# Halo queries of two heads in one attention unit, turned by plain transposes

## The chip, the cores and the metric

The kernel runs on the 8 cores of one Trainium2 chip. Each core computes its own 256 of 2048 tokens and shares nothing with the others while it runs. The metric is the device time of the slowest core, in microseconds.

## The reference, cut to what matters

Two layers. Layer 0 is differential attention with 4 heads beside a pooling branch; layer 1 is sliding-window attention. The change lies in layer 0's attention:

```python
s = jnp.einsum('bqhcd,bkhcd->bhcqk', qi, k).astype(jnp.float32) * scale   # c = 2 components
mask = key_chunk[None, :] <= q_chunk[:, None]                              # chunks of 64 tokens
p = jax.nn.softmax(jnp.where(mask[None, None, None], s, -jnp.inf), axis=-1)
a = p[:, :, 0] - lam * p[:, :, 1]
o = jnp.einsum('bhqk,bkhd->bqhd', a.astype(v.dtype), v)
```

Every head has two components of 64 dimensions, each with a softmax of its own, and the weights of the second are taken off those of the first. Layer 1 looks back one chunk, so every core also needs layer 0 for the 64 tokens ahead of its own: the halo.

## The kernel before, in words

Four stages follow each other, each with a program for every engine: `input_projection` (L157 on), `attention_and_pooling` (L914 on), `layer0_output` and `layer1`. Queries, keys, values and gates of the first go through DRAM tensors `d[...]`; all DMAs are issued by SyncE, in one queue.

**Units.** The attention works through units, each up to 128 query rows against all 2048 keys. Before, a head has three: `"halo"`, `0` and `1` (its own 256 queries in two halves), so there are 12. In a main unit the 128 rows are 128 queries, and both components are computed apart (`parts(u)` is 2). In a halo unit the rows are 64 queries in their first component and the same 64 in their second; DRAM rows of zeros beside them make one accumulation over both components' keys give each row its own score (L1221 to L1224). That has one part.

**Chunks (slots).** A unit's keys go in four chunks of 512 (`NCH`; the last of a halo has 256). For a chunk and a part TensorE makes the scores in one of four banks, as high and low float parts in two matmuls (L1227, L1231) or four for a halo. VectorE takes the row maximum (`maxima`, L1129), ScalarE the exponential and its sum (`exponentials`, L1066). After the last chunk VectorE puts the maxima of all chunks on one level (`shifts`, L1139 to L1144), ScalarE turns that into factors (L1074), and VectorE makes one weight per row, part and chunk (`weights`, L1153 to L1161), with lambda in it.

**Joining.** GpSimd scales the second part's exponentials by these weights (L1039), and for the last chunk also the first part's (L1045) and adds the two (L1050). For the other three chunks VectorE scales the first part and adds the second in one operation (`join`, L1170). A halo unit has no joins: GpSimd scales its four chunks (L1039), and the two halves of its rows are added when they are turned.

**Turning and values.** TensorE turns each tile of 128 keys: by a transpose (L1252), or for a halo by a matmul with `c.fold`, two stacked 64 x 64 identities, which adds the component rows (L1250). ScalarE copies the result to `wt` (L1079), and TensorE multiplies it with the values, 16 tiles of 128 keys a head (`values`, L1271). `wt` has 64 + 256 + 64 columns, the halo of an even head at the left, of an odd one at the right.

**Order.** Each engine has a fixed order. TensorE in the slot of unit u and chunk n: turn chunk n of unit u-2, score the next chunk, and where `values_at` says so two tiles of values. Values of head h go over eight slots from the last slot of unit 3h+4 on; for the last head all of them come after the last transposes. VectorE in unit u: maxima of chunk 0, weights of u-1, other maxima, shifts of u, joins of u-1. ScalarE in a slot: exponentials, then the copy for unit u-2. GpSimd starts on a unit when its weights are ready.

**Around it.** At the end of the projection SyncE loads the keys of head 0, then halo queries of pair 0 (`load_halo_queries`, L121), queries of head 0 (L129), more keys, and so on (L503 to L518). The first score waits for halo and queries together. After the attention, ScalarE splits early weights of the output projection (L1116), VectorE their rests (L1194), and TensorE's first product of `layer0_output` (L1545) waits for the last of them.

## Time and profile before

| what | value |
|---|---|
| device time, 3 runs | 571.46, 573.51, 576.50 us, median 573.51 |
| profiled execution, its own time | 570.63 us |
| its span on core 2, the slowest | 568.8 us (cores 560.5 to 568.8) |
| mean granted TensorE clock of core 2 | 0.957 |
| PE busy | 503.6 us, 89% of the span |
| DVE, ACT, POOL busy | 348.6, 285.0, 174.3 us |
| attention stage, first score to last value product | 281.1 to 407.0 us |

PE is TensorE, PEld its weight loads, DVE VectorE, ACT ScalarE, POOL GpSimd, SP SyncE. The span runs from the first to the last instruction of a core. Busy time of PE counts pipelined matmuls with their whole length, so the distance between two starts is the better price of a matmul. A row of a timeline has start and length in us, line, operation, output and inputs, count, and in brackets the idle time before it with what ended it; rows with a count above one are merged. A row of the windows has the stretch, its length, the busy time (and instructions) of PE, PEld, DVE, ACT and POOL, the granted clock, the share of the DMA engines and GB/s.

### The profile page before, as it was taken

What the parts mean: (1) busy time and instruction counts of PE and PEld (TensorE: products, weight loads), DVE (VectorE), ACT (ScalarE), POOL (GpSimd) and SP (SyncE); (2) the same over time, 40 slices, a digit from 0 to 9 for tenths busy, and PEclk for the clock granted to TensorE, in tenths of its full rate; (3) what the DMA queues carried; (4) which work ended last, traced back from release to release, by engine and by line L of the source; (5) the groups of instructions that cost most, each with busy time, mean ns of one, the idle gap of its engine ahead of it and who ended that gap; (6) DMA issues with size and microseconds to landing.
All of it is one profiled execution on the core that took longest, in us unless ns stands there. A gap on an engine that the chain in (4) does not pass through costs nothing.

```text
span 568.8 us, 8384 instructions; the slowest of 8 cores (560.5 to 568.8 us)
## 1 busy us (share of the span) xinstructions
PE 503.6 (89%) x2992; PEld 439.6 (77%) x2992; DVE 348.6 (61%) x674; ACT 285.0 (50%) x674; POOL 174.3 (31%) x204
## 2 busy tenths in 40 slices
PE   3806999999999999999897999997988989898895
PEld 2806989999898998998875777775775778797774
DVE  3337826638475756541189676765564699768763
ACT  4433434434333444431286868686634554476742
POOL 0413611305142413340035434345011035742101
PEclk9966999999999999999899999998999989799898
DMA  7632698536457463358999527201753237752131
GB/s 210 224 117 89 197 299 265 182 99 197 138 202 245 135 212 121 93 158 175 205 229 279 121 66 158 72 3 47 222 174 136 75 110 213 208 162 93 55 112 74
DMA packets 51675, 87.77 MB, mean 154 GB/s; under 512 B 7794, under 2 KB 30450, under 8 KB 51634
## 3 DMA queue, kind: packets, MB, share of 16 engines
q1 hardware_dynamic: 51634, 87.24, 52.6%
q8 instruction: 24, 0.39, 0.3%
q14 instruction: 17, 0.14, 0.1%
HBM read 68.28 MB, written 16.52 MB: 149 GB/s over the span
## 4 chain that ended last, share of the span: by engine, by line
PE 65%; DVE 15%; ACT 6%; DMA 6%; issue 3%; POOL 3%; SPq 1%; ACTq 0%; DVEq 0%
PE bank L900 36%; PE bank L1271 5%; PE bank L1227 3%; DMA in_xt<-in_xt 2%; DVE stock L1873 2%; DVE heads L1886 2%; DMA in_w_raw<-in_w_in 2%; PE bank L1231 2%; PE bank L1250 2%; DMA stock<-q_lo 2%; DVE da_neg_max L1129 2%; PE bank L1545 1%; DVE da_first L1170 1%; PE bank L1547 1%; PE bank L1546 1%
## 5 line engine op out<-in xcount | busy, mean ns | idle before, releaser
L687 POOL TENSOR_TENSOR in_stage<-in_direct,in_rotated 128x256 f32<-128x256 f32 (+1 forms) x36 | 36.0, 999 | 144.7 <-DVE in_rotated L785 137.9
L900 PE MATMUL bank<-in_hn_lo,stock 128*128 128x256 f32 x256 | 73.1, 285 | 0.0
L900 PE MATMUL bank<-in_hn_hi,stock 128*128 128x256 f32 x256 | 49.9, 292 | 18.2 <-DVE in_u L721 18.2
L599 ACT ACTIVATE in_rounded<-in_stage 128x256 fp32r<-128x256 f32 (+1 forms) x36 | 15.2, 422 | 100.4 <-POOL in_stage L687 91.9
L1129 DVE TENSOR_REDUCE da_neg_max<-bank 128x1 f32<-128x512 f32 (+1 forms) x96 | 50.8, 574 | 19.8 <-PE bank L1224 11.1
L900 PEld LDWEIGHTS bank<-in_hn_hi,stock 128*128 128x128 f32 x256 | 41.8, 197 | 18.5 <-issue 18.4
L900 PE MATMUL bank<-stock,in_hn_lo 128*128 128x512 f32 x128 | 50.6, 396 | 0.0
L900 PEld LDWEIGHTS bank<-in_hn_lo,stock 128*128 128x128 f32 x256 | 49.3, 193 | 0.1
L900 PE MATMUL bank<-second_home,stock 128*128 128x256 f32 x256 | 47.6, 282 | 0.0
L1066 ACT ACTIVATE da_first<-bank,da_neg_max 128x512 f32<-128x512 f32 (+2 forms) x56 | 34.3, 619 | 24.9 <-DVE da_neg_max L1129 24.6
L106 PE MATMUL bank<-hn_hi,stock 128*128 128x256 f32 (+1 forms) x144 | 43.8, 304 | 3.0 <-DVE hn_lo L1503 1.6
L107 PE MATMUL bank<-hn_lo,stock 128*128 128x256 f32 (+1 forms) x144 | 42.8, 297 | 0.0
L108 PE MATMUL bank<-hn_hi,stock 128*128 128x256 f32 (+1 forms) x144 | 42.7, 296 | 0.0
L900 PE MATMUL bank<-in_hn_hi,in_w_hi 128*128 128x320 f32 (+1 forms) x96 | 31.2, 325 | 11.5 <-DVE in_hn_lo L706 9.9
L900 PEld LDWEIGHTS bank<-second_home,stock 128*128 128x128 f32 x256 | 40.1, 188 | 0.0
L900 PE MATMUL bank<-stock,in_hn_hi 128*128 128x512 f32 x128 | 40.1, 394 | 0.0
L900 PE MATMUL bank<-stock,second_home 128*128 128x512 f32 x128 | 39.9, 393 | 0.0
L1039 POOL TENSOR_SCALAR da_second<-da_second,da_weight 128x512 f32<-128x512 f32 (+2 forms) x40 | 25.6, 660 | 42.5 <-DVE da_weight L1161 42.5
L528 DVE TENSOR_TENSOR in_w_lo<-in_w_raw,in_w_hi 128x1024 fp32r<-128x1024 f32 (+1 forms) x13 | 14.9, 1143 | 31.5 <-ACT in_w_hi L540 31.4
L706 DVE SCALAR_TENSOR_TENSOR in_hn_lo<-in_xt,in_gain,second_home 128x256 fp32r<-128x256 f32 x32 | 20.9, 694 | 20.2 <-ACT second_home L551 19.8
L106 PEld LDWEIGHTS bank<-hn_hi,stock 128*128 128x128 f32 x144 | 29.3, 203 | 4.2 <-DVE stock L1873 1.7
L1227 PE MATMUL bank<-stock 128*128 128x512 f32 (+1 forms) x64 | 29.1, 454 | 3.8 <-ACT da_first L1066 3.8
(260 smaller groups left out, 1415.3 us busy)
## 6 DMA issues: line engine op xcount, KB each, us to landing
in_w_raw<-in_w_in SPq DMA_DIRECT2D x23, 512.0 KB, 4.5
raw<-in_w_in SPq DMA_DIRECT2D x18, 512.0 KB, 4.4
stock<-k SPq DMA_DIRECT2D x32, 256.0 KB, 9.5
in_xt<-in_xt SPq DMA_DIRECT2D x28, 256.0 KB, 4.0
in_x_rows<-in_x_rows SPq DMA_DIRECT2D x12, 512.0 KB, 5.6
k<-in_rounded SPq DMA_DIRECT2D x32, 128.0 KB, 3.9
k<-in_stage SPq DMA_DIRECT2D x32, 128.0 KB, 3.9
v<-in_stage SPq DMA_DIRECT2D x16, 256.0 KB, 4.2
```

Source lines behind the costliest of these rows:

```text
L106: pe.matmul(bank, c.w_hi[:, r, cols], c.hn1_hi[:, k, tok], start=(k == 0), stop=False)
L107: pe.matmul(bank, c.w_hi[:, r, cols], c.hn1_lo[:, k, tok], start=False, stop=False)
L108: last = pe.matmul(bank, c.w_lo[:, r, cols], c.hn1_hi[:, k, tok], start=False, stop=(k == KT - 1))
L599: act.activation(rounded[r % ROUNDS][:, 0:n], stage[i % STAGES][:, 0:n].bitcast(F32), ACT.Copy).then_inc(rounded_ready, 1)
L687: pool.tensor_tensor(stage[i % STAGES][:, 0:n].bitcast(F32), direct[r % 2][:, 0:n], rotated[r % 2][:, 0:n], ALU.add).then_inc(roped, 1)
L706: lo = dve.scalar_tensor_tensor(hn_lo[buf][:, k], chunk_tile(n)[:, j], gain[:, k:k + 1], hn_hi[buf][:, k].bitcast(F32), ALU.mult, ALU.subt ...
L900: mm = pe.matmul(bank, still, moving, start=(k == 0 and n_pass == 0), stop=(k == KT - 1 and n_pass == 2))
L1039: last = pool.tensor_scalar(block_of, block_of, weight[u % 2][:, m, span:span + 1], 1.0, ALU.mult, ALU.mult)
L1066: e = act.activation(probs(u, m)[:, at:at + keys], s_bank[s % 4][:, inside:inside + keys], ACT.Exp, bias=neg_max[u % 2][:, m, span:span + ...
L1129: top = dve.tensor_reduce(neg_max[u % 2][:, m, span:span + 1], s_bank[s % 4][:, inside:inside + keys], AX.X, ALU.max, negate=True)
L1227: pe.matmul(bank, q_hi[:, 2 * h + m, q], k_stack[r][:, m, at:at + keys], start=True, stop=False)
L1271: mm = pe.matmul(o_bank[h % 2][:, seen.start - cols.start:seen.stop - cols.start], v[h % 2][:, k], wt[:, k, seen], start=(k == 0), stop=(k ...
```

## The change

The halo queries of heads a and a+1 become one unit: rows 0 to 63 are the halo of head a, rows 64 to 127 that of head a+1, and its two parts are the two components, as in every other unit. So there are 10 units, in the order (a, 0), (a, 1), (a, halo), (a+1, 0), (a+1, 1) for a = 0 and 2, and all of them have two parts, joins and plain transposes. In DRAM and SBUF a component's halo queries stand as [head a | 64 zeros | head a+1]; four matmuls over the keys of both heads, with the window of 128 columns moved by 64, fill a score bank. `c.fold` and `c.lam_halo` go. The copy to `wt` writes both halo columns of a tile at once. Values go in runs of 3, 3, 3, 3, 2 and 2 tiles over six slots from chunk 1 of the second unit after a head's last. On SyncE's queue halo queries come behind the queries and keys they stood ahead of, the keys of heads 2 and 3 are loaded ahead of the values of head 2, and the first score waits for the queries of head 0 alone. The diff, cut to its core:

```diff
-            sp.dma_start(halo[half * HD:(half + 1) * HD, heads].rearrange("p h m q -> p (h m q)").bitcast(F32),
-                         d[name][:, heads].rearrange("p h m q -> p (h m q)")).then_inc(c.q_loaded[2 * pair], 16)
+            sp.dma_start(halo[half * HD:(half + 1) * HD, pair].rearrange("p m q -> p (m q)").bitcast(F32),
+                         d[name][:, pair].rearrange("p m q -> p (m q)")).then_inc(c.q_loaded[2 * pair + 1], 16)
...
-                    load_halo_queries(sp, c, d, 0)
                     load_queries(sp, c, d, 0)
                     load_keys(sp, c, d, 1, 1)
+                    load_halo_queries(sp, c, d, 0)
                 if i == first_tail + 2:
                     load_queries(sp, c, d, 1)
-                    load_halo_queries(sp, c, d, 1)
...
                     load_queries(sp, c, d, 3)
+                    load_halo_queries(sp, c, d, 1)
...
-    units = [(h, kind) for h in range(HEADS) for kind in kinds]
+    units = [unit for a in range(0, HEADS, 2) for unit in ((a, 0), (a, 1), (a, "halo"), (a + 1, 0), (a + 1, 1))]
+    UNITS, PARTS = len(units), 2
...
-    TURNED, LAG, TOGETHER = PER + 1, PER + 3, 2
-    values_at = {(PER * h + TURNED + n // NCH, n % NCH): (h, TOGETHER * (n - NCH + 1))
-                 for h in range(HEADS) for n in range(NCH - 1, NCH - 1 + TILES // TOGETHER)}
+    last_unit = [units.index((h, "halo") if h % 2 == 0 else (h, 1)) for h in range(HEADS)]
+    TURNED, LAG = 2, 3
+    RUNS = (3, 3, 3, 3, 2, 2)
+    values_at = {(last_unit[h] + TURNED + (n + 1) // NCH, (n + 1) % NCH): (h, sum(RUNS[:n]), sum(RUNS[:n + 1]))
+                 for h in range(HEADS) for n in range(len(RUNS))}
...
-                sp.wait_ge(scores, score_base[PER * (g - 1)])
+                sp.wait_ge(scores, score_base[last_unit[g - 2] + 1])
                 for half in range(KEY_HALVES):
                     load_keys(sp, c, d, g, half)
+            for g in range(2, HEADS):
                 sp.wait_ge(output, g - 1)
                 load_values(sp, c, d, g)
...
-                if n == 0 and u >= 2 and parts(u) == 2 and parts(u - 2) == 2:
-                    act.wait_ge(joined, (NCH - 1) * (mains.index(u - 2) + 1))
-                    act.wait_ge(last_joined, mains.index(u - 2) + 1)
+                if n == 0 and u >= 2:
+                    act.wait_ge(joined, (NCH - 1) * (u - 1))
+                    act.wait_ge(last_joined, u - 1)
...
-                if parts(u) == 2:
-                    dve.wait_ge(scaled, NCH * u + n + 1)
...
+                dve.wait_ge(scaled, NCH * u + n + 1)
...
                     if kind == "halo":
-                        pe.matmul(bank, halo_hi[:, h, 0], k_stack[r][:, 0, at:at + keys], start=True, stop=False)
-                        pe.matmul(bank, halo_lo[:, h, 0], k_stack[r][:, 0, at:at + keys], start=False, stop=False)
-                        pe.matmul(bank, halo_hi[:, h, 1], k_stack[r][:, 1, at:at + keys], start=False, stop=False)
-                        mm = pe.matmul(bank, halo_lo[:, h, 1], k_stack[r][:, 1, at:at + keys], start=False, stop=True)
+                        for r in range(2):
+                            pe.matmul(bank, halo_hi[:, h // 2, m, r * HALO:r * HALO + P], k_stack[r][:, m, at:at + keys], start=(r == 0), stop=False)
+                            mm = pe.matmul(bank, halo_lo[:, h // 2, m, r * HALO:r * HALO + P], k_stack[r][:, m, at:at + keys], start=False, stop=(r == 1))
...
-                    if parts(u) == 1:
-                        tr = pe.matmul(t_bank[n % 2][:, k * HALO:(k + 1) * HALO], tile, c.fold[:], start=True, stop=True)
-                    else:
-                        tr = pe.transpose(t_bank[n % 2][:, k * P:(k + 1) * P], tile, c.ident[:])
+                    tr = pe.transpose(t_bank[n % 2][:, k * P:(k + 1) * P], tile, c.ident[:])
```

## Rows read from the trace of the kernel before

**Rows 1.** Windows, core 2: stretch, length, busy time of each engine, clock.

```profile
281.00:283.00 2.00, 1.94 (x5) 1.56 (x6) 0.00 (x0) 0.63 (x1) 0.00 (x0) 0.55 1.02 220
...
283.00:284.60 1.60, 1.60 (x6) 1.22 (x5) 0.69 (x1) 0.78 (x2) 0.00 (x0) 0.50 1.02 223
...
308.20:336.40 28.20, 25.48 (x135) 19.78 (x135) 20.54 (x54) 20.62 (x65) 14.02 (x23) 1.00 0.45 109
```

**Rows 2.** Chain of waits, 255 to 440 us: start, length, what.

```profile
270.79 10.22 DMA stock<-q_lo
...
342.64 0.44 PE bank L1252 x4
...
346.28 1.08 PE bank L1271 x4
...
347.36 0.84 PE bank L1250 x8
```

**Rows 3.** Timeline of TensorE: start, length, line, operation, idle before and releaser.

```profile
281.06 0.69 PE L1221 MATMUL bank<-stock 128*128 128x512 f32 x1 [1.76 <-DMA stock<-q_lo]
...
313.07 0.50 PE L1227 MATMUL bank<-stock 128*128 128x512 f32 x1 [1.98 <-ACT da_first L1066]
...
336.06 0.28 PE L1224 MATMUL bank<-stock 128*128 128x256 f32 x1
...
341.23 0.50 PE L1227 MATMUL bank<-stock 128*128 128x512 f32 x1 [0.74 <-ACT da_first L1066]
...
348.00 0.48 PE L1227 MATMUL bank<-stock 128*128 128x512 f32 x1
...
349.01 1.24 PE L1271 MATMUL bank<-da_wt,second_home 128*128 128x320 f32 x4
```

**Rows 4.** Timeline of VectorE, 278 to 385 us.

```profile
300.15 0.90 DVE L1139 TENSOR_TENSOR da_visible_max<-da_neg_max,hidden 128x10 f32<-128x10 f32 x1
...
307.89 3.63 DVE L1170 SCALAR_TENSOR_TENSOR da_first<-da_first,da_weight,da_second 128x512 f32<-128x512 f32 x3
...
337.61 2.07 DVE L1170 SCALAR_TENSOR_TENSOR da_first<-da_first,da_weight,da_second 128x512 f32<-128x512 f32 x3
...
341.39 3.73 DVE L1129 TENSOR_REDUCE da_neg_max<-bank 128x1 f32<-128x512 f32 x8
...
345.15 0.17 DVE L1139 TENSOR_TENSOR da_visible_max<-da_neg_max,hidden 128x10 f32<-128x10 f32 x1
...
348.33 0.17 DVE L1153 CUSTOM_DVE_ANT_0 da_part<-da_factor,da_sums 128x5 f32<-128x5 f32 x1 [1.31 <-ACT da_factor L1074]
...
349.24 1.28 DVE L1129 TENSOR_REDUCE da_neg_max<-bank 128x1 f32<-128x512 f32 x2
...
382.80 1.42 DVE L1129 TENSOR_REDUCE da_neg_max<-bank 128x1 f32<-128x256 f32 x4 [1.71 <-PE bank L1231]
```

**Rows 5.** Timeline of GpSimd, 278 to 393 us.

```profile
296.31 2.83 POOL L1039 TENSOR_SCALAR da_second<-da_second,da_weight 128x512 f32<-128x512 f32 x5 [4.62 <-DVE da_weight L1161]
...
300.02 1.01 POOL L1050 TENSOR_TENSOR da_first<-da_first,da_second 128x384 f32<-128x384 f32 x1
...
313.43 2.48 POOL L1039 TENSOR_SCALAR da_first<-da_first,da_weight 128x512 f32<-128x512 f32 x4 [2.45 <-DVE da_weight L1161]
...
336.01 1.28 POOL L1050 TENSOR_TENSOR da_first<-da_first,da_second 128x512 f32<-128x512 f32 x1
...
387.80 5.54 POOL L1039 TENSOR_SCALAR da_second<-da_second,da_weight 128x512 f32<-128x512 f32 x5 [5.51 <-DVE da_weight L1161]
```

**Rows 6.** The page's DMA issues: KB each, median us to landing.

```profile
stock<-k SPq DMA_DIRECT2D x32, 256.0 KB, 9.5
```

**Rows 7.** Timeline of all engines after the last unit, 396 to 407 us.

```profile
396.61 10.36 PE L1271 MATMUL bank<-da_wt,second_home 128*128 128x320 f32 x32
...
403.31 1.22 DVE L1194 TENSOR_TENSOR stock<-raw,stock 128x1024 fp32r<-128x1024 f32 x1
...
406.73 0.47 PE L1545 MATMUL bank<-stock,hn_hi 128*128 128x512 f32 x1
```

More of the change, by code:

```diff
@@ L954, in n_spans, with weight_tiles @@
         return NCH if units[u][1] == "halo" else NCH + 1
-    def weight_columns(u):
-        h, kind = units[u]
-        if kind == "halo":
-            return slice(0, HALO) if h % 2 == 0 else slice(QN, QN + HALO)
-        return slice(HALO + kind * P, HALO + (kind + 1) * P)
+    def weight_tiles(wt, u, tiles):
+        if units[u][1] == "halo":
+            return wt[:, tiles].rearrange("p k (b t) -> p k b t", t=HALO)[:, :, 0:6:5]
+        at = HALO + units[u][1] * P
+        return wt[:, tiles, at:at + P].rearrange("p k (b t) -> p k b t", t=HALO)
     def head_columns(h):
         return slice(0, QN) if h % 2 == 0 else slice(HALO, HALO + QN)
-    score_base = [NCH * sum(parts(v) for v in range(u)) for u in range(UNITS + 1)]
-    mains = [u for u in range(UNITS) if parts(u) == 2]
+    score_base = [NCH * PARTS * u for u in range(UNITS + 1)]
     with ExitStack() as ctx:
@@ L1123, in maxima @@
             def maxima(u, n):
[L1124 to L1125 removed]
+                for m in range(PARTS):
+                    s = score_base[u] + PARTS * n + m
                     dve.wait_ge(scores, s + 1)
@@ L1165, in join @@
             def join(u, n):
[L1166 to L1171 removed]
+                dve.wait_ge(scaled, NCH * u + n + 1)
+                for span, at, keys in spans(u, n):
+                    to, other = probs(u, 0)[:, at:at + keys], probs(u, 1)[:, at:at + keys]
+                    both = dve.scalar_tensor_tensor(to, to, weight[u % 2][:, 0, span:span + 1], other, ALU.mult, ALU.add)
+                both.then_inc(joined, 1)
             for u in range(UNITS + 1):
@@ L1295, in run_tensor @@
                         values(*values_at[u, n])
-            for k in range(TOGETHER, TILES, TOGETHER):
-                values(HEADS - 1, k)
+            for n in range(NCH):
+                if (UNITS + 2, n) in values_at:
+                    values(*values_at[UNITS + 2, n])
         c.early_weights, c.early_y, c.heads_taken = (w_ready, EARLY), (y_lo_ready, 1), (taken, HEADS)
```

118 lines of the change are left out of this document (47 added, 71 removed).

## The prediction

> **What bounds the kernel now.** I read the windows first, to see which stretch the change touches and how full each engine is there. A head of the attention in steady state takes 28.2 us; TensorE is busy 25.5 us of them, VectorE 20.5, ScalarE 20.6, GpSimd 14.0 [rows 1]. So TensorE bounds it, but other engines are near enough to take over. The chain of waits says the same: from 318 to 364 us it is nearly all TensorE in pieces like those of [rows 2], broken at one place in each head, where VectorE shifts, joins and takes the next maxima. The timeline of TensorE shows that place as a hole: the halo's last score starts at 336.06, and the score that needs the next unit's first exponential starts at 341.23 [rows 3]. I call it the handover: last score to that score, 5.05 us after the end of the former, with the work of two slots inside.
>
> **Prices on TensorE** [rows 2, 3]. A chunk of scores (four 512-column matmuls) 1.01 us (348.00 to 349.01). Four plain transposes 0.35 to 0.44; I take 0.35, since the next score follows so soon. Four folds 0.81 to 0.84, because each is two recorded matmuls. Value products of two tiles 1.08, so 0.54 a tile and 8.2 a head (the last two tiles are narrower).
>
> **Part 1, folds become transposes.** Per pair of heads 28 folds (5.9 us) give way to 14 transposes (1.3 us). Twice that is 9.2 us of TensorE, all in slots that TensorE bounds before: a gain of up to 9.2 if nothing else takes over.
>
> **Part 2, the halo unit has two components.** Score matmuls stay 32 per pair (a halo slot now takes 2 x 0.97 = 1.94 us, once instead of twice). Maxima and exponentials stay eight chunks per pair. ScalarE copies 4 chunks of 512 columns instead of 8 of 256; its last copies and sums fall by about 1 us per pair, off the path. New on VectorE: three joins per pair, 2.0 us together (the three at 337.61) [rows 4], against one set of shifts and weights saved (0.5 + 0.9 us less the small operations kept). GpSimd runs four scalings, one more scaling and an addition in place of eight scalings. None is large; what counts is where they stand.
>
> **Part 3, every unit is now alike, and each has a loop through GpSimd.** From one unit's weights to the next: GpSimd scales and adds 4.7 us (296.31 to 301.03) for a first query half, 0.4 more for a second, 3.7 for a halo [rows 5] (2.48 for four scalings, and an estimated 0.5 and 0.7 for the scaling and the addition of 256 columns, half the width of the 1.28 at 336.01). VectorE meanwhile takes eight maxima, 3.73 to 3.85 us. Its next step, a tensor_tensor on the shift, took 0.90 us where GpSimd was adding, and ended as the addition ended; the one at 345.15 took 0.17 [rows 4, 5]. So while GpSimd adds, it waits. Then 0.35, joins 2.0, two maxima 1.2, weights 0.9 (348.33 to 349.24). The loop is 4.7 + 0.1 + 0.35 + 2.0 + 1.2 + 0.9 = 9.3 us, 9.8 for a second half; after a halo GpSimd is done first and VectorE's own work makes 8.4. The Trainium skill, SBUF — State Buffer, section SBUF: two separate sides, has the port pair that VectorE and GpSimd share as an exclusive lock for a whole instruction, on VectorE's side for operations with two SBUF inputs; the 0.90 us at 300.15 agrees. Without any such wait every pitch would be 8.4 and the sum 2.3 us lower.
> Two waits are new. ScalarE's first exponential of every unit u waits for the joins and GpSimd's addition of u-2, with its copies queued behind it; both end before the maxima that it needs anyway, so nothing. TensorE's halo transposes wait for joins instead of scalings; the score behind them is what the handover in part 4 prices.
>
> **Part 4, ten units laid end to end** (units 0 to 9; a handover of a main unit is 5.05 + 1.0 for its longer last maxima = 6.05, of the new halo 5.45).
> Start: TensorE's projection ends near 279.3, the first score waits for q_lo until 281.06, after 1.76 us idle; that query took 10.22 us from issue to landing [rows 2, 3]. The halo loads (four of 128 KB) no longer stand ahead of that query; at the 220 GB/s of that stretch [rows 1] 0.5 MB is 2.3 us, more than the wait. I take 279.5, bounded by 279.3, where TensorE comes free, and 281.1, as now. The clock was 0.55 just after that idle [rows 1], the lower level; after hardly any wait I take the upper.
> Unit 0: maxima from 280.4, done 285.3; shifts, two maxima, ScalarE's last exponentials, weights: 288.0 (the row at 348.33 has a wait of 1.31 for ScalarE [rows 4]; here it has no copies to do, so I take 0.2).
> Weights of units 1, 2, 3: 297.3, 307.1, 315.5 by the pitches 9.3, 9.8, 8.4. TensorE has 5 to 9 us to do in each and is not the bound.
> Unit 4 on, the values of head 0 come in: six slots of 1.36 plus 8.2 is 16.4 us, longer than VectorE's loop over the same slots. From 314.9 the last score of unit 5 ends 15.0 later, 329.9; handover 335.9; six slots of units 6 and 7 (two main, three halo of 2.29, one half) 11.0 plus 8.2, to the last score of the halo 353.7; handover 359.2; unit 8 one pitch of 8.4, 367.6; unit 9 four more pieces, 4.0, and maxima, 372.6. In the trace those maxima end at 384.2 (382.80 + 1.42) and GpSimd starts the last unit at 387.80 [rows 4, 5]. That is **-11.6**.
> The same prices applied to a head of before give about 1.2 us too little in 28.2, lost in matmuls paced by single exponentials. VectorE's pitches cover most such places; I add back **+2.0**.
>
> **Part 5, the tail.** The chain after the last weights, GpSimd's 5.54 us and what follows it [rows 5], stays. Then 32 matmuls of values, all 16 tiles, take 10.36 us [rows 7]. Now 6 tiles go before the last transposes, in time in which TensorE idles, leaving 10: 3.2 us less at 0.54 a tile, 4.1 at the pace of those 32. But the next product needs VectorE's early weights, whose last subtraction ends at 403.31 + 1.22 = 404.53, and that hangs on ScalarE's copies after GpSimd's addition, not on the values. Products start at 406.73 [rows 7]. So at most **-2.2** comes through. The query, halo and key loads moved on SyncE's queue (pair 1's halo now behind values and two queries) are needed some 20 and 50 us after their issue; if that cover went, each would cost up to those 10.2 us from issue to landing. The keys of head 2 had three units to land in and have two, about 18 us, against 9.5 [rows 6]. SyncE waits for unit 4's scores ahead of the values of head 2, but those scores come before head 0's values end, which it waited for before. Constants, the zero rows in DRAM and the smaller buffers I cost at nothing: VectorE and the queue have slack in the projection.
>
> **Sum:** -11.6 + 2.0 - 2.2 = -11.8. The profiled run took 570.63 us (span 568.8), 2.9 under the median of 573.51. So 558.8 beside the profiled run, 561.7 beside the median; I say 561.
>
> **Rivals.** *The clock.* In units 1 to 3 and 8 TensorE works 5 us in 9 and has holes of about 2 us. For: a hole of 1.76 us was followed by a clock of 0.55 and 0.50 [rows 1], the 1.2 GHz level, where two matmuls' time buys one; those 3.6 us cost 1.7 us of work. Against: 1.98 us idle before 313.07 [rows 3] left the mean of that head at 1.00 [rows 1]. Five falls, half of each hidden, give back 4 to 5 us: 566. The Trainium skill, TensorE: Matmul & The Clock Gate, section Part 4: PE-mode transpose, says that transposes do not count as activity as matmuls do; folds become transposes, so this rule speaks against the change, and no row here tests it alone.
> *The port takes all of the gain.* Joins starting inside GpSimd's scalings, not its last addition, took 3.63 for three instead of 2.07, and GpSimd's five scalings 5.54 instead of 2.83 [rows 4, 5]. If that cost about 1.2 us a unit in nine, the 11.8 is gone: 572.
> *The port makes it slower.* If each unit's joins fall among the scalings in full, the pitch is 9.8 + 2.7 for GpSimd plus part of the joins' 1.1, some 12.8 us; nine of them from 288.0 reach 403 instead of 387.8: +15, less the tail, 586. The point from which it is slower is a mean pitch of (387.8 - 288.0) / 9 = 11.1 us from weights to weights. Against it: VectorE has 3.9 us of maxima, which need no second input, between weights and joins, so joins meet the addition alone.
> *More than forecast.* If a tensor_tensor slips in ahead of the addition (4 x 1.0 us) and the 2.0 isn't needed: 555.
> *The change does not do what it says*: the counts of matmuls leave no such way, except that a pair's halo tiles still must be turned, which is counted.
>
> **Chances.** Forecast 0.58 (own range 557 to 565), clock 0.14 (566), more 0.08 (555), port eats it 0.11 (572), port slower 0.09 (586). About 1% is what can be told from no change. Faster by over 1% is 0.58 + 0.14 + 0.08 = 0.80, within 1% 0.11, slower 0.09. The unknown costs run from -2.3 to 0 at the start, -4.2 to 0 in the tail, 0 to +5 in clock. Leaving out most of the port cases, the range is 554 to 568.
>
> **What would show it.** Right: no fold matmuls, 28 transposes at 0.35 to 0.44 us per four; TensorE's first score before 280; weights to weights 9 to 10 us in units 1 to 3 with the shift's first operation ending with GpSimd's addition; about 16 and 19 us for the values of heads 0 and 1; the last GpSimd block at 375 to 379; ten tiles of values after the last transposes, and products still behind the early weights. Wrong: a clock under 1.00 between 290 and 370, joins above 2.5 us in most units, or GpSimd's five scalings well above 3.

## The result: half of the forecast gain, and where the rest went

The changed kernel took 566.93 us in the median of four runs (565.91 to 568.25), the kernel before, run beside it, 573.22 us (571.46 to 576.50). The ratio is 0.9885, 95% interval 0.9836 to 0.9934: 6.3 us faster where 11.8 were forecast. The sign and the range held; the size was missed by half, and one part of the sum came out with the wrong sign. Ratios here and below leave out executions in which the cores of a die ran several per cent longer at a lower clock; the medians of the experiments include them.

The head of the page of the changed kernel (line 1 the span, then busy time of each engine):

```profile
span 564.1 us, 8187 instructions; the slowest of 8 cores (558.6 to 564.1 us)
PE 495.2 (88%) x2908; PEld 428.3 (76%) x2908; DVE 352.8 (63%) x668; ACT 282.7 (50%) x664; POOL 167.7 (30%) x200
```

TensorE lost 8.4 us of busy time, VectorE gained 4.2. To see where the span changed I read the same six marks in both traces on every core, and took means over the eight cores, since the slowest core is another one in each profile. The low part of y is the second half of the split activations that TensorE multiplies in the output stage; its mark, like every mark here, is the start of the operation:

| from, to (mean of 8 cores, us) | before | after | change | forecast |
|---|---|---|---|---|
| start to first score | 278.4 | 277.2 | -1.2 | -1.6 |
| first score to GpSimd's last block | 105.3 | 98.1 | -7.2 | -8.0 (-10.0 + 2.0) |
| that block to the first product of the output | 18.6 | 19.5 | +0.9 | -2.2 |
| first product to the low part of y | 13.6 | 15.1 | +1.5 | 0 |
| low part of y to the last product | 27.3 | 28.7 | +1.4 | 0 |
| last product to the end | 121.1 | 122.1 | +1.0 | 0 |
| span | 564.3 | 560.7 | -3.6 | -11.8 |

The first two rows won 8.4 us; the four after them gave 4.8 back. On the slowest core of each the same six are -2.6, -8.8, +1.9, +1.5, +1.6 and +1.7, which makes the -4.7 between the spans. The forecast was worked out on core 2, whose stage was 1.5 us longer than the mean: it said 96.7 us for the stage, 98.7 with the 2.0, and the mean of the changed kernel is 98.1.

**The stage.** Timeline of GpSimd, changed kernel, core 1; L1026 scales the second component, L1036 is the addition:

```profile
288.13 2.83 POOL L1026 TENSOR_SCALAR da_second<-da_second,da_weight 128x512 f32<-128x512 f32 x5 [33.63 <-DVE da_weight L1146]
291.84 1.04 POOL L1036 TENSOR_TENSOR da_first<-da_first,da_second 128x384 f32<-128x384 f32 x1
297.08 2.94 POOL L1026 TENSOR_SCALAR da_second<-da_second,da_weight 128x512 f32<-128x512 f32 x5 [4.19 <-DVE da_weight L1146]
301.00 1.28 POOL L1036 TENSOR_TENSOR da_first<-da_first,da_second 128x512 f32<-128x512 f32 x1
306.47 2.48 POOL L1026 TENSOR_SCALAR da_second<-da_second,da_weight 128x512 f32<-128x512 f32 x4 [4.19 <-DVE da_weight L1146]
...
315.05 2.83 POOL L1026 TENSOR_SCALAR da_second<-da_second,da_weight 128x512 f32<-128x512 f32 x5 [4.82 <-DVE da_weight L1146]
...
376.45 5.54 POOL L1026 TENSOR_SCALAR da_second<-da_second,da_weight 128x512 f32<-128x512 f32 x5 [3.80 <-DVE da_weight L1146]
```

The blocks start where the weights come: pitches 8.95, 9.39 and 8.58 against the forecast 9.3, 9.8 and 8.4; the last block starts at 376.45, forecast 376.2 before the 2.0 added back. VectorE in the first two and the last of these units:

```profile
291.83 0.17 DVE L1125 TENSOR_TENSOR da_visible_max<-da_neg_max,hidden 128x10 f32<-128x10 f32 x1
...
292.24 0.68 DVE L1130 TENSOR_TENSOR da_shift<-da_least,da_visible_max 128x10 f32<-128x10 f32 x1
292.84 2.06 DVE L1154 SCALAR_TENSOR_TENSOR da_first<-da_first,da_weight,da_second 128x512 f32<-128x512 f32 x3
...
301.17 1.14 DVE L1130 TENSOR_TENSOR da_shift<-da_least,da_visible_max 128x8 f32<-128x8 f32 x1
...
377.18 3.15 DVE L1154 SCALAR_TENSOR_TENSOR da_first<-da_first,da_weight,da_second 128x512 f32<-128x512 f32 x3 [0.82 <-POOL da_second L1026]
```

An operation on 10 numbers a row takes 0.68 us and ends at 292.92, as GpSimd's addition does (291.84 + 1.04 = 292.88); the same line in the next unit takes 1.14 and ends at 302.31, beside 302.28. Undisturbed it takes 0.17, as in e8 below. Joins take 2.06 everywhere but in the last unit, where they fall among GpSimd's scalings (3.15, and 5.54 for the scalings instead of 2.83).

**The tail.** Timeline of core 1 behind the last block:

```profile
381.31 1.28 ACT L1097 ACT_TABLE_LOAD   x1
382.60 1.09 ACT L1065 ACTIVATE da_wt<-bank 128x512 f32<-128x512 f32 x2
382.98 1.26 POOL L1036 TENSOR_TENSOR da_first<-da_first,da_second 128x512 f32<-128x512 f32 x1
383.34 3.43 PE L1249 MATMUL bank<-da_wt,second_home 128*128 128x320 f32 x6 [1.67 <-ACT da_wt L1065]
386.57 0.75 PE L1230 MATMUL bank<-ident,da_first 128*128 128x128 f32 x4
387.16 1.78 PE L1249 MATMUL bank<-da_wt,second_home 128*128 128x320 f32 x6
388.78 0.60 PE L1230 MATMUL bank<-ident,da_first 128*128 128x128 f32 x4
389.21 5.12 PE L1249 MATMUL bank<-da_wt,second_home 128*128 128x320 f32 x20
...
389.91 2.00 ACT L1102 ACTIVATE stock<-raw 128x1024 fp32r<-128x1024 f32 x2
...
391.06 2.36 DVE L1178 TENSOR_TENSOR stock<-raw,stock 128x1024 fp32r<-128x1024 f32 x2 [9.33 <-ACT stock L1102]
...
394.74 2.35 DVE L1178 TENSOR_TENSOR stock<-raw,stock 128x1024 fp32r<-128x1024 f32 x2
...
397.24 0.76 PE L1524 MATMUL bank<-stock,hn_hi 128*128 128x512 f32 x1 [2.90 <-DVE stock L1178]
```

Read it from the bottom. TensorE waits 2.90 us for VectorE's early weights, VectorE waited 9.33 for ScalarE's split of the weights at L1102, and on ScalarE that split stands behind the copies of the turned tiles. The last four transposes start at 388.78, but GpSimd's addition, which they need, ended at 384.24. What stood before them is TensorE's own queue: two runs of three value tiles (L1249), of which the first took 3.43 us. The windows of that core say why it took twice the 1.78 of the second (the column behind POOL's is the granted clock; rows from 382 to 434 us):

```profile
382.00:384.00 2.00, 0.66 (x2) 0.50 (x3) 0.00 (x0) 1.68 (x3) 1.92 (x3) 0.86 0.00 0
384.00:386.00 2.00, 2.00 (x5) 1.25 (x4) 0.00 (x0) 0.00 (x0) 0.24 (x1) 0.50 0.00 0
...
398.00:400.00 2.00, 2.00 (x6) 1.51 (x6) 0.85 (x1) 0.00 (x0) 0.00 (x0) 0.50 0.88 180
...
426.00:430.00 4.00, 2.68 (x8) 1.47 (x9) 3.30 (x6) 2.27 (x7) 1.27 (x1) 0.73 0.01 4
430.00:434.00 4.00, 4.00 (x16) 2.25 (x15) 3.25 (x4) 2.63 (x9) 1.28 (x1) 0.84 0.00 0
```

Three falls of the clock to its lower level (0.50, 1.2 GHz): behind the 1.67 us idle before the moved tiles, behind the 2.90 us before the first product, and behind 2.27 us of idle before the products at 427. The three are not alike over the cores. The first came on cores 1 and 7 alone: on the other six the same three tiles take 1.85 us behind the same 1.67 us of idle, and the product starts 19.1 us after the block instead of 20.8. The second came on all eight. So did the third, on core 5 already behind the 1.77 us of idle before it.

### The profile page after: what moved, and what is told of

Its sections match the earlier page's. It is cut to its first block, busy times and chain, and to the rows that moved or that the text cites. A ratio compares the mean times of both kernels' runs of the same rounds, so it can differ in the third digit from the quotient of the medians.

```text
span 564.1 us, 8187 instructions; the slowest of 8 cores (558.6 to 564.1 us)
## 1 busy us (share of the span) xinstructions
PE 495.2 (88%) x2908; PEld 428.3 (76%) x2908; DVE 352.8 (63%) x668; ACT 282.7 (50%) x664; POOL 167.7 (30%) x200
## 4 chain that ended last, share of the span: by engine, by line
PE 68%; DVE 16%; ACT 8%; DMA 4%; issue 2%; POOL 1%; SPq 1%; DVEq 0%; ACTq 0%
PE bank L894 39%; PE bank L1249 5%; DVE da_neg_max L1115 3%; DMA in_xt<-in_xt 2%; DVE stock L1852 2%; PE bank L106 2%; PE bank L1230 2%; PE bank L108 2%; PE bank L107 2%; PE bank L1524 2%; DMA in_w_raw<-in_w_in 2%; PE bank L1526 2%; PE bank L1525 2%; DVE heads L1865 2%; PE bank L1211 1%
## 5 line engine op out<-in xcount | busy, mean ns | idle before, releaser
L686 POOL TENSOR_TENSOR in_stage<-in_direct,in_rotated 128x256 f32<-128x256 f32 (+1 forms) x36 | 33.3, 925 | 147.4 <-DVE in_rotated L779 121.4
L1115 DVE TENSOR_REDUCE da_neg_max<-bank 128x1 f32<-128x512 f32 (+1 forms) x96 | 49.9, 571 | 13.6 <-PE bank L1215 7.8
L894 PEld LDWEIGHTS bank<-in_hn_hi,stock 128*128 128x128 f32 x256 | 41.8, 197 | 19.5 <-issue 19.4
L1026 POOL TENSOR_SCALAR da_second<-da_second,da_weight 128x512 f32<-128x512 f32 (+2 forms) x48 | 30.6, 658 | 79.9 <-DVE da_weight L1146 79.9
L894 PE MATMUL bank<-in_hn_hi,in_w_hi 128*128 128x320 f32 (+1 forms) x96 | 30.8, 321 | 10.9 <-DVE in_hn_lo L705 10.9
L1052 ACT ACTIVATE da_first<-bank,da_neg_max 128x512 f32<-128x512 f32 (+2 forms) x48 | 29.0, 609 | 14.9 <-DVE da_neg_max L1115 13.0
```

The costliest lines, as they stand in the source:

```text
L686: pool.tensor_tensor(stage[i % STAGES][:, 0:n].bitcast(F32), direct[r % 2][:, 0:n], rotated[r % 2][:, 0:n], ALU.add).then_inc(roped, 1)
L894: mm = pe.matmul(bank, still, moving, start=(k == 0 and n_pass == 0), stop=(k == KT - 1 and n_pass == 2))
L1026: last = pool.tensor_scalar(block_of, block_of, weight[u % 2][:, 1, span:span + 1], 1.0, ALU.mult, ALU.mult)
L1052: e = act.activation(probs(u, m)[:, at:at + keys], s_bank[s % 4][:, inside:inside + keys], ACT.Exp, bias=neg_max[u % 2][:, m, span:span + ...
L1115: top = dve.tensor_reduce(neg_max[u % 2][:, m, span:span + 1], s_bank[s % 4][:, inside:inside + keys], AX.X, ALU.max, negate=True)
```

## The experiments

Twelve kernels in three groups; those of a group ran on one chip beside the kernel before (median 573.86, 572.15 and 572.76 us). "Block to turn" is the time from the start of GpSimd's last block to the start of the last transpose, in the mean of eight cores (before 8.6, after 11.4). Each row is read from one profiled execution of its kernel.

| kernel | ratio to before, 95% interval | stage | block to turn | block to product | product to low y | low y to last | last to end |
|---|---|---|---|---|---|---|---|
| a0_after | 0.9873 (0.9834 to 0.9911) | 98.1 | 11.0 | 19.1 | 15.1 | 28.3 | 122.6 |
| e1_values_last | 0.9812 (0.9773 to 0.9851) | 98.1 | 8.3 | 16.9 | 13.6 | 28.7 | 122.5 |
| e2_table_late | 0.9838 (0.9799 to 0.9878) | 98.2 | 9.5 | 17.7 | 14.6 | 28.3 | 122.5 |
| e4_keep_busy | 0.9836 (0.9780 to 0.9892) | 98.3 | 11.0 | 19.1 | 13.6 | 27.7 | 122.1 |
| e7_before_transpose | 0.9956 (0.9911 to 1.0001) | 101.0 | 8.5 | 18.7 | 13.6 | 27.9 | 122.2 |
| e6_turn_by_matmul | 0.9921 (0.9892 to 0.9949) | 99.3 | 11.4 | 19.5 | 15.1 | 28.7 | 121.5 |
| e8_no_addition | 0.9883 (0.9820 to 0.9947) | 96.8 | 11.8 | 19.9 | 15.1 | 28.5 | 122.0 |
| e5_halo_first | 0.9921 (0.9884 to 0.9958) | 97.6 | 11.2 | 19.3 | 15.4 | 28.4 | 122.7 |
| e9_hold_clock | 0.9763 (0.9733 to 0.9794) | 98.0 | 8.3 | 17.5 | 13.6 | 27.1 | 122.4 |
| e10_vector_last | 0.9786 (0.9751 to 0.9821) | 98.1 | 7.8 | 16.3 | 13.6 | 27.9 | 122.5 |
| e11_both | 0.9757 (0.9727 to 0.9786) | 98.1 | 7.7 | 16.1 | 13.5 | 27.2 | 122.9 |
| e12_before_hold | 1.0008 (0.9983 to 1.0033) | 105.8 | 8.6 | 18.6 | 13.6 | 27.2 | 122.3 |

### The tail: order or clock

**a0_after** is the changed kernel again, as the measure for its group.

> The changed kernel as it is, on the same chip as the three beside it. Its profile had, from the start of GpSimd's last block of scalings, 19.1 to 20.8 us to the first product of the output projection (17.8 to 19.4 before the change). All theories: 0.985 to 0.993 of the kernel before.

Measured: 565.73 us, ratio 0.9873. The last transpose starts 11.0 us after the block, and 15.1 us pass to the low part of y. No core of this execution lost its clock ahead of the moved tiles, with the same 1.67 us of idle before them:

```profile
383.54 1.85 PE L1249 MATMUL bank<-da_wt,second_home 128*128 128x320 f32 x6 [1.67 <-ACT da_wt L1065]
```

**e1_values_last** puts all 16 value tiles of the last head behind the last transposes, as the kernel before has them.

```diff
-            for n in range(NCH):
-                if (UNITS + 2, n) in values_at:
-                    values(*values_at[UNITS + 2, n])
+            for n in range(len(RUNS)):
+                values(HEADS - 1, sum(RUNS[:n]), sum(RUNS[:n + 1]))
```

> The changed kernel with the last head's 16 value tiles put back behind the last transposes, as before the change. Theory ORDER (the six tiles moved ahead stand in TensorE's order before transposes that ScalarE's last copy, and so the early weights, wait for): last transposes start within 0.3 us of GpSimd's addition instead of 4.7 after it, early weights ready about 4.5 us sooner, first product 17.8 to 19 us after GpSimd's last block; 1.5 to 3 us faster than the changed kernel. Rival CLOCK (the order costs nothing by itself, the values run at the lower clock wherever they stand after the idle time): first product at 19 to 21 us as in the changed kernel, no gain. Rival GAIN (as I predicted, the moved tiles save up to 2.2 us): 2 us slower than the changed kernel.

Measured: 562.01 us, 3.7 less than the changed kernel beside it. Its TensorE on core 1:

```profile
381.22 0.66 PE L1230 MATMUL bank<-ident,da_first 128*128 128x128 f32 x4 [1.58 <-ACT da_wt L1065]
382.35 0.63 PE L1230 MATMUL bank<-ident,da_first 128*128 128x128 f32 x4 [0.47 <-POOL da_first L1036]
382.81 8.36 PE L1249 MATMUL bank<-da_wt,second_home 128*128 128x320 f32 x32
390.92 0.48 PE L1523 MATMUL bank<-stock,hn_hi 128*128 128x512 f32 x1
```

The last transposes now wait for the addition itself, start 0.15 us after its end (380.94 + 1.26 = 382.20), and the last of them starts 8.3 us after the block. The early weights are ready before the values are done, so that the first product follows without a wait, 16.5 or 16.6 us after the block on six cores. Doing less ahead of the transposes gives 2.2 us to the first product and spares the idle that took the clock (13.6 us to the low part of y on all cores, 15.1 in a0_after). ORDER had 17.8 to 19 us to the first product and 1.5 to 3 us in all; 16.9 and 3.7 are better than either. So the order was the cause of the late weights.

Against the kernel before, whose order it has, e1 also comes 1.7 us sooner to the first product (16.9 against 18.6; e9 below, the same up to there, has 17.5). Its 32 value matmuls take 8.36 us on this core; in the kernel before they take 9.3 to 10.9 us on the eight cores, at a granted clock of 0.80 on core 2:

```profile
396.60:407.00 10.40, 10.40 (x35) 7.30 (x34) 6.04 (x5) 5.54 (x6) 0.00 (x0) 0.80 0.56 141
```

So the kernel before loses clock in its tail too, on every core, but ahead of the first product.

**e2_table_late** leaves the tiles and moves ScalarE's table load of 1.28 us (L1097) from ahead of the copies that the last transposes and values wait for to behind the squares of the output stage.

```diff
-                if u == UNITS:
-                    act.preload_act_table_set("natural_log_exp_and_others")
...
             split_w(EARLY)
+            act.preload_act_table_set("natural_log_exp_and_others")
```

> The changed kernel with ScalarE's table load (1.28 us, between its copies for the last two units) moved behind the square and the first later weight split of the output projection, where ScalarE waits. Theory ORDER: ScalarE's copy that the first moved value tiles wait for comes 1.3 us sooner, so the TensorE order before the last transposes shrinks by that; and if TensorE's idle time before them falls from 1.7 to about 0.4 us, the clock may stay at its upper level, which takes another 1.8 us off the first three tiles: last transposes 0.5 to 1.5 us after GpSimd's addition, 2.5 to 5 us faster than the changed kernel. CLOCK: the same if the clock stays up, 0 to 1 us if it falls. GAIN: 0 to 1.3 us.

Measured: 563.34 us. TensorE's wait ahead of the moved tiles shrinks from 1.67 to 0.25 us:

```profile
381.27 1.85 PE L1246 MATMUL bank<-da_wt,second_home 128*128 128x320 f32 x6 [0.25 <-ACT da_wt L1065]
```

The last transposes come 1.4 us earlier than in a0_after, and the first product too (17.7 against 19.1). The tiles take 1.85 us as there, so this is the table load's 1.28 us and not the clock. It is a bit over half of what e1 gives to the last transpose, by another way: the tiles still stand ahead, but start in time. The whole is 2.4 us, just under the 2.5 to 5 of ORDER, whose part for the clock of the tiles had nothing to give here.

**e4_keep_busy** leaves the order too and fills TensorE's idle time with spare 128-column matmuls, eight ahead of the moved tiles, twelve ahead of the first product. Nobody reads their results.

```diff
+                    if (u, n) == (UNITS + 1, 1):
+                        busy(FIRST)
...
+            busy(SECOND)
```

> The changed kernel with idle TensorE filled: 8 spare matmuls (128 columns, float32, 0.21 us each) before the first moved value tiles and 12 after the last value tile, into a score bank that nothing reads. CLOCK: granted clock 1.00 from the last unit to the products; the first three tiles take 1.6 us instead of 3.4, the first twelve products 2.8 instead of 4.4; 2 to 4 us faster than the changed kernel, although the spare work itself may stand in the way by some tenths. ORDER alone: under 1 us, since the transposes still stand behind 3.3 us of values.

Timeline of TensorE, core 1:

```profile
379.34 1.95 PE L1264 MATMUL bank<-ones,ident 128*128 128x128 f32 x16
...
390.32 2.84 PE L1264 MATMUL bank<-ones,ident 128*128 128x128 f32 x24
```

And its windows, core 1:

```profile
376.00:396.00 20.00, 19.64 (x115) 16.05 (x114) 10.82 (x10) 12.93 (x18) 6.00 (x6) 1.00 0.27 79
```

Measured: ratio 0.9836 against 0.9873 beside it, with intervals that overlap. The clock stays at 1.00 from 376 to 434 on the core shown. The first product comes no earlier than in a0_after (19.1 both), so the order's part is untouched; but from there to the low part of y it takes 13.6 us on every core instead of 15.1. That 1.5 is the clock's. It is less than the 2 to 4 that CLOCK gave, since a0_after had lost nothing on the moved tiles.

**e9_hold_clock and e12_before_hold.** After e1 one thing was left: with the same waits in the output stage, four of its cores took 30.3 us from the low part of y to the last product and four 27.1, a mean of 28.7. e10 below, which has the same tail from the first product on, has a mean of 27.9 in its profile. e9 is e1 with seven and nine spare matmuls in the two holes of that stage, e12 the kernel before with the same.

```diff
+                if n == EARLY:
+                    busy(7)
                 if n >= EARLY:
                     pe.wait_ge(y_ready, 1)
...
+            busy(9)
             pe.wait_ge(post_done, 2)
```

> The variant with all of the last head's values behind the transposes, and in the output projection of layer 0 seven spare 128-column matmuls (0.24 us each in the run that kept TensorE busy) in the 1.77 us that TensorE waits for y's low part, and nine in the 2.27 us that it waits for the first out_xs. Their results go to a bank that nobody reads any more. In the variant without them four of eight cores take 30.3 us from the first product after that wait to the last product and the other four 27.1, with the same waits in both. CLOCK (the 3.2 us are the clock, which falls after idle time on some cores): all eight cores at 27.0 to 27.3 us, granted clock 1.00 from 404 to 434, 1.6 us in the mean of the cores, ratio to the kernel before 0.978 to 0.980 where the variant without gave 0.981. POWER (the clock is taken from cores that work too much, whatever the idle time): spare work changes nothing or makes it worse, some cores at 30.3 us or more, ratio 0.981 to 0.985.

> The kernel before with the spare matmuls of the output projection alone. There y's low part to the last product took 27.1 us on most cores (27.32 in the mean of eight). CLOCK: nothing to win there, 27.1 us on all cores, ratio 0.998 to 1.000; so that what the changed kernel lost in this stretch is a clock that fell and not longer work. POWER: the spare work makes the clock fall where it did not, 28 to 30 us on some cores, ratio 1.001 to 1.006.

The windows of core 1 in e1, and of core 1 in e9, between the same marks:

```profile
404.00:408.00 4.00, 2.22 (x10) 1.60 (x9) 3.52 (x3) 2.35 (x3) 0.00 (x0) 0.94 0.35 137
408.00:412.00 4.00, 4.00 (x13) 3.16 (x12) 0.25 (x1) 0.00 (x0) 0.00 (x0) 0.64 0.68 249
...
420.00:424.00 4.00, 2.90 (x7) 1.62 (x8) 3.30 (x6) 2.28 (x8) 1.36 (x2) 0.64 0.01 4
```

```profile
404.00:408.00 4.00, 3.80 (x24) 3.22 (x23) 3.05 (x3) 2.81 (x3) 0.00 (x0) 1.00 0.73 232
408.00:412.00 4.00, 4.00 (x19) 3.30 (x18) 0.71 (x1) 0.00 (x0) 0.00 (x0) 1.00 0.26 60
...
420.00:424.00 4.00, 4.00 (x18) 2.37 (x19) 3.27 (x5) 2.03 (x6) 1.89 (x2) 1.00 0.00 0
```

Measured: with the holes filled all 16 cores of both runs take 27.1 or 27.2 us. e9 takes 559.83 us, ratio 0.9763, a little below what CLOCK gave; e12 573.07, ratio 1.0008 (0.9983 to 1.0033), which both theories allow. POWER falls by the stretch itself: no core takes 28 us or more, and spare work cost nothing that shows. It was worth 1.6 us a core in the mean in e9, and next to nothing in the kernel before, where seven of eight cores had kept their clock in this stretch. That the changed kernel loses more here than the kernel before is not shown: e7 below, with the tail of the kernel before, lost it on four cores of eight (27.9).

**e10_vector_last and e11_both.** In e10 VectorE joins the last unit's last chunk too, and GpSimd neither scales its first component nor adds. e11 is e10 and e9 together.

```diff
                     last.then_inc(scaled, 1)
+                if u == UNITS - 1:
+                    continue
...
+            join(UNITS - 1, NCH - 1)
             dve.wait_ge(output, HEADS - 1)
...
-                if n < NCH - 1:
+                if n < NCH - 1 or u == UNITS - 1:
                     pe.wait_ge(joined, (NCH - 1) * u + n + 1)
```

> The variant with all of the last head's values behind the transposes, and in the last unit alone the last chunk is joined by VectorE as the other three are, so that GpSimd neither scales the first component nor adds. CHAIN (the last unit's chain through GpSimd sets the tail): the join ends 1.1 to 1.4 us earlier than GpSimd's addition (382.20 on core 1 of the variant without), the last transposes and all that follows by 1.0 to 1.4 us: GpSimd's last block to the last turn 7.0 to 7.4 us instead of 8.3, to the first product 15.5 to 15.9 instead of 16.9, ratio 0.978 to 0.980. TABLE (ScalarE's table load of 1.28 us and the copies behind it are as late as the addition): the last turn moves by 0.3 to 0.5 us only, first product by the same, ratio 0.980 to 0.981.

> Both edits of the two runs before this one together. If they add up (they lie in different stretches): first product 15.5 to 15.9 us after GpSimd's last block, y's low part to the last product 27.0 to 27.3 us on all cores, 2.6 to 3.0 us below the variant with the values last, ratio 0.974 to 0.977. If a later stretch takes it back (the clock falls elsewhere instead), last product to end is longer by what was won, ratio 0.978 to 0.981.

e10's VectorE and ScalarE, core 1:

```profile
381.50 1.28 ACT L1099 ACT_TABLE_LOAD   x1
382.20 0.88 DVE L1156 SCALAR_TENSOR_TENSOR da_first<-da_first,da_weight,da_second 128x256 f32<-128x256 f32 x2 [0.30 <-POOL da_second L1026]
```

Measured: the join ends 6.45 us after GpSimd's block starts (376.63 to 383.08), where the addition of e1 ended after 7.79: 1.3 earlier, as CHAIN has it. The last transpose starts 7.7 us after the block on six cores instead of 8.3, so 0.6 is all that arrives; the transposes before these wait for the copy behind the table load. TABLE gave 0.3 to 0.5, CHAIN 0.9 to 1.3; what was measured lies between and nearer to TABLE. Ratio 0.9786; the first product comes after 15.9 us on the six cores, and after 17.5 on the two that lost their clock behind the 1.58 us of idle that the table load leaves. e11: 559.47 us, 0.9757 (0.9727 to 0.9786), the fastest mean; against e9 the 0.4 us can't be told from nothing, and 2.6 to 3.0 below e1 had been expected. It is the version to keep or, more simply, e9: both beat the two kernels of the case.

### The stage: what the gain is made of

**e7_before_transpose** is the kernel before with transposes in place of the folding products in its halo units; it leaves out the halo's second component.

```diff
-                        tr = pe.matmul(t_bank[n % 2][:, k * HALO:(k + 1) * HALO], tile, c.fold[:], start=True, stop=True)
+                        tr = pe.transpose(t_bank[n % 2][:, k * P:(k + 1) * P], tile, c.ident[:])
```

> The kernel before with its folds replaced by plain transposes of the same 56 tiles, of which ScalarE copies the first 64 columns, so the halo's second component is left out. Theory TURNS (TensorE time in the folds was on the path): four tiles take 0.44 instead of 0.84 us, 14 tiles a head; the steady head falls from 28.2 to about 26.8 us and the stage (first score to GpSimd's last block) from 105.3 us in mean to 101, 4 us of the 7 that the change took off. Rival UNITS (the gain came from two units and their handovers less, TensorE's turns had slack): under 1 us off the stage.

Measured: the stage takes 101.0 us, 4.2 of the 7.2 that the change saves. Two lines of GpSimd, one head apart, are 26.78 us apart on core 0 where the kernel before has 28.16 (338.46 to 366.62):

```profile
332.07 2.48 POOL L1039 TENSOR_SCALAR da_first<-da_first,da_weight 128x512 f32<-128x512 f32 x4 [4.29 <-DVE da_weight L1161]
...
358.85 2.48 POOL L1039 TENSOR_SCALAR da_first<-da_first,da_weight 128x512 f32<-128x512 f32 x4 [4.29 <-DVE da_weight L1161]
```

So TURNS explains somewhat over half. The other 3.0 is what is left for the rest of the change, one halo unit less per pair above all; no run takes it alone.

**e6_turn_by_matmul** is the changed kernel with its halo tiles turned by a matmul with the identity.

```diff
+                    if units[u][1] == "halo":
+                        tr = pe.matmul(t_bank[n % 2][:, k * P:(k + 1) * P], tile, c.ident[:], start=True, stop=True)
```

> The changed kernel with the halo's 28 tiles turned by a float32 matmul with the identity instead of a transpose: same result, about 0.21 instead of 0.11 us a tile, 3 us of TensorE more in units 4 and 9. Both are units where values make TensorE the bound. TURNS: stage 98.0 to about 100.5 or 101. UNITS: stage up by less than 1 us.

```profile
318.28 1.05 PE L1231 MATMUL bank<-ident,da_first 128*128 128x128 f32 x8
319.09 0.47 PE L1211 MATMUL bank<-stock 128*128 128x512 f32 x1
```

Measured: four tiles take 0.81 us from start to next start, where four transposes take 0.44 in the chain of the changed kernel, so 28 tiles are 2.6 us of TensorE; the stage is 1.3 longer. That lies between TURNS and UNITS: half of it shows, half is hidden. In the mean the marks of the tail stay where they were, and the granted clock is 1.00 from 290 to 370 us on all eight cores with either, so here it does not matter to the clock by which of the two a halo tile is turned. The Trainium skill, TensorE: Matmul & The Clock Gate, Part 4: PE-mode transpose, says that transposes do not count as activity as matmuls do; a loss by that rule would have shown between 290 and 370 us, where the window of the changed kernel has a clock of 1.00, on core 1 as on the seven others:

```profile
290.00:370.00 80.00, 73.65 (x360) 53.35 (x360) 67.20 (x181) 64.17 (x199) 36.83 (x62) 1.00 0.56 137
```

**e8_no_addition** is the changed kernel without GpSimd's addition, the last unit's too; it leaves the second component out of every unit's last chunk.

> The changed kernel without GpSimd's addition for the last chunk (0.7 to 1.3 us a unit), so the second component is left out there. Theory PORT (in units bounded by VectorE its small two-input operation waits for the addition to end): that wait of 0.5 to 1.1 us, seen in units 1 and 2, goes; weights to weights 8.4 to 8.5 us there instead of 8.95 and 9.4; stage 98.0 to about 96.5; after it the last unit's chain is 1.3 us shorter. Rival NO PORT (the wait came from elsewhere, as from the semaphore of the step ahead): the pitches stay at 8.95 and 9.4, stage 98.0.

```profile
292.81 0.17 DVE L1126 TENSOR_TENSOR da_shift<-da_least,da_visible_max 128x10 f32<-128x10 f32 x1
...
301.23 0.17 DVE L1126 TENSOR_TENSOR da_shift<-da_least,da_visible_max 128x8 f32<-128x8 f32 x1
```

Measured: the shift's third operation takes 0.17 us in both units (0.68 and 1.14 before), the pitches are 8.71, 8.41 and 8.57, the stage is 1.3 us shorter. That VectorE waited for GpSimd's addition holds: in the rival's case the wait would have stayed.

**e5_halo_first** is the changed kernel with pair 0's halo queries put back ahead of head 0's; those of pair 1 stay where the change put them.

> The changed kernel with both halo loads back where they stood on SyncE's queue, ahead of the queries of head 0 and behind those of head 1. Theory START (0.5 MB ahead of the first query delays the first score and lets the clock fall): first score 0.5 to 2 us later than in the changed kernel, in some cores with a clock of about 0.5 behind it. Rival: the first score waits for TensorE's own projection or for keys, and no core moves by more than 0.3 us. The stage after the first score stays 98.0.

```profile
280.30 0.50 PE L1211 MATMUL bank<-stock 128*128 128x512 f32 x1 [2.30 <-DMA stock<-q_lo]
```

Measured: four of eight cores wait 1.54 to 3.52 us for the query again (the row is core 1); in the changed kernel one core waited 0.64, in a0_after none. So the wait of START is shown. What it is worth is not: the first score comes at 277.9 in the mean, and the profiles with the changed order spread from 276.5 to 278.2.

## Why the prediction was right or wrong

**Part 1 (transposes)**, right: no folds are left, four transposes take 0.44 us. Of TensorE's saving one half to three quarters comes through: 1.3 of 2.6 us in e6, 4.2 of the some 5.6 that 14 groups of four at 0.40 make in e7.

**Part 3 (the loop through GpSimd)**, right in size: three pitches of 26.92 us in all, forecast 27.5, though two of them, 8.95 and 8.58, lie under the 9 to 10 that I had named as a sign. One detail missed: the shift's third operation meets the addition, not its first, which starts at 291.83, just ahead of the addition at 291.84. The Trainium skill, SBUF — State Buffer, section SBUF: two separate sides, says that an operation with two SBUF inputs and a GpSimd instruction that reads SBUF exclude each other for the whole instruction. The rows agree: the small operation ends with the addition both times, and e8 takes the wait away.

**Part 4 (units laid end to end)**, right: last score of unit 5 ends at 330.4 on core 1 (forecast 329.9), the halo's of unit 7 at 354.4 (353.7), the last block starts at 376.45 (376.2, or 378.2 with the 2.0 added). That the 2.0 seems not needed is partly luck: the stage took 97.9 us where 96.7 was forecast without it, so 1.2 of it was, and a first score at 278.5 instead of 279.5 hid this. The mean of the cores won 8.4 to this mark where 9.6 was forecast.

**Part 5 (the tail)** is the step that failed. It said: "at most -2.2 comes through", because products wait for early weights that hang "on ScalarE's copies after GpSimd's addition, not on the values". The dependence was right and the conclusion wrong. I took the six tiles as work "in time in which TensorE idles" and didn't ask what stands behind them in TensorE's queue: the last two groups of transposes. Rows of before that I had not drawn on say what that idle time is, in the timeline of core 2:

```profile
391.25 1.28 ACT L1111 ACT_TABLE_LOAD   x1
...
393.20 0.66 PE L1252 MATMUL bank<-ident,da_first 128*128 128x128 f32 x4 [1.58 <-ACT da_wt L1079]
...
395.73 1.09 PE L1252 MATMUL bank<-ident,da_first 128*128 128x128 f32 x4 [1.88 <-POOL da_first L1050]
```

The first of the two holes is a wait for ScalarE's copy behind a table load, and the moved tiles need such a copy too. So they start late, and the transposes stand behind them: 4.5 us after the addition's end on core 1, 2.9 on the six cores that kept their clock, not 0.15. The last early weight is then ready 20.64 us after the block's start on core 1 (394.74 + 2.35 - 376.45), where it was 16.73 (404.53 - 387.80) [rows 5, 7]. The term was -2.2; the mean of the cores measured +0.9, and 0.4 of that is the clock that cores 1 and 7 lost (a0_after, without that loss, has +0.5). The 4.1 "at the pace of those 32" was besides a price at a granted clock of 0.80, which I had not read.

**The clock**, a rival at 0.14, was put in the wrong place. The windows show 1.00 from 290 to 370 in the changed kernel, in the units for which I feared it. It fell in the tail instead: +1.5 us from the first product to the low part of y, shown by e4, and +1.4 after that. That this stretch's excess over 27.1 is clock is shown by e9. With 0.9 ahead of the first product these make 3.8 of the 4.8 us given back. The sum put both stretches at no change, without asking what the clock would do there. The second of them is not surely the change's: the same two holes, 1.77 and 2.27 us, are in the kernel before, where seven cores of eight kept their clock in its profile and four of eight in that of e7.

**The number.** 566.93 us lies outside the 557 to 565 that I gave the forecast itself, and on the 566 of the rival of the clock. That is luck: this rival had its falls in units 1 to 3 and 8, where none came, and the loss is in part the order of the tail.

**The last 1.0 us**, from the last product to the end, I can't put down to the change: e7 and e12, which have the old attention, take 122.2 and 122.3 us there, as the changed kernels do (121.5 to 122.9). The profile of before at 121.1 seems to have been at the short end of what this stretch takes. What sets it is open.

**The rivals on the port** (572 and 586) fall: joins at 2.06 in all units but the last, scalings at 2.8 to 2.9 (five of them; 2.5 for the halo's four).

With the tail's order put back and two holes filled, e9 is at 0.9763 of the kernel before, some 13.6 us, more than the 11.8 forecast; e12 shows that the spare work alone gives the kernel before nothing that can be told. Part of e9's gain has no term in the forecast: its first product comes 17.5 us after the block, where the kernel before and e12 have 18.6.

## What to carry to other kernels

Work that is moved into an engine's idle time stands ahead of whatever that engine was waiting to do: check that it can start when the idle starts and ends before the wait would have, and follow what is queued behind it to the end of the chain. On TensorE add that a hole of two to three microseconds before or behind moved work may halve the clock for what follows (in the changed kernel behind 2.90 us on eight cores of eight, in e2 on six, and behind 1.67 on two); where a hole can't be closed, spare matmuls in it cost nothing that showed here and kept the stretch behind them at full clock on every core. Price the loop that passes through every engine, by durations taken from rows in which the same neighbours run: here the stage came out within one per cent of its length.

## What the runs showed of the hardware

A hole of the same length may or may not drop the clock. In e1 the same 1.77 and 2.27 us of idle left four cores with 27.1 us and took four to 30.3 (0.64 in two windows of core 1); in the changed kernel all eight lost 1.6, in its second profile (a0_after) six of eight, in the kernel before one of eight. The Trainium skill, TensorE: Matmul & The Clock Gate, Part 1, section What's actually happening, says that the gate's monitor runs free of the program, so that the point of change depends on where the work lands in it. That equal holes end differently from core to core agrees; no run here shows the monitor itself.

Spare matmuls of 128 columns in fp32 cost 0.24 us each (16 recorded in 1.95 us for 8). In e4, e9 and e12 nothing beside them was seen to slow down, and the clock did not fall in or just behind them on any core.

VectorE operations with two SBUF inputs and GpSimd's cost each other most when both do long runs: 0.5 or 1.0 us for one small operation against one addition, but 1.1 us for VectorE and 2.7 for GpSimd where three joins meet five scalings (3.15 for 2.06, 5.54 for 2.83). The first of these is shown by e8; for the second no run takes one of the two away.
